# Own-row products undivided with 64 columns stationary, the halves of the array on different output columns; norms on 128 partitions

## The edit

- Only dk and xT, xr (and the probabilities of mix_x) are still divided. Every other chunk is used as it came, in float32: 64 own rows are the stationary operand, and two matmuls, one on each half of the array's output columns, take different 256 columns of the chunk. The host orders the columns of these weights for it. `wo` and `down` chunks are cut as 256 input rows by 1024 columns and fill 128 partitions x 512.
- Scores, z, memory scores and memory mixing take one undivided product instead of three passes.
- Transposes of own-row blocks are two instead of four, and no halves are added.
- Eleven slots of 8 KB at first, 15 after the last scores and 17 after mix_x; a slot for each chunk is chosen by when it comes free.
- The norms work on 128 partitions x 512; the statistics of the two halves of a row are joined by two small matmuls (`lnstat`). Their parameters come as two rows and are spread by matmuls (`lnrow`).
- The bias band is fetched once for 64 partitions and copied to the others by VectorE.
- The square of the MLP moves from GpSimd to ScalarE, the convolution from GpSimd to VectorE. The order of the blocks changes.

```diff
-RAW = 7
-HI = 4
+SLOTS = 11
...
+chunk up0 0
+chunk up0 1; stage up0
+chunk up1 0; fold up0
...
+chunk down7 0
+chunk down7 1; norm2; lnstat 1
...
+OPENED_BY = [("scores", HEADS - 1)] * 4 + [("mix_x", 7)] * 2
...
-            def two_pass(dst, lhs_hl, rhs, start, stop):
-                if len(rhs) == 1:
-                    return pe.matmul(dst, lhs_hl.bitcast(F32), rhs[0], start=start, stop=stop)
-                pe.matmul(dst, lhs_hl, rhs[0], start=start, stop=False)
-                return pe.matmul(dst, lhs_hl, rhs[1], start=False, stop=stop)
+            def column_halves(dst, stationary, moving, start, stop):
+                for a in range(2):
+                    mm = pe.matmul(dst[a * T:(a + 1) * T], stationary[a], moving[a], start=start, stop=stop)
+                return mm
...
-                            mm = two_pass(a[:], lhs[:, kk, :], cols(k, 0, NB), start, stop)
+                        mm = column_halves(dst[:, 0:HB], st, [w[:, k * NB + a * HB:k * NB + (a + 1) * HB] for a in range(2)],
+                                           start, stop and not conv)
+                        if conv:
+                            ends = xo[:, kk, TH - 32:TH]
+                            for f in range(4):
+                                at_col = k * NB + (0, 2, 1, 3)[f] * P
+                                mm = pe.matmul(dst[32 * f:32 * f + 32, HB:HB + P], ends, w[:, at_col:at_col + P], start=False,
+                                               stop=stop)
...
-                    for i in range(4):
-                        src = stage[b % 2][:, i * P:(i + 1) * P]
-                        if name[:2] == "up":
-                            mm = pe.matmul(t[:, i * T:(i + 1) * T], src, fold[:], start=True, stop=True)
-                        else:
-                            mm = pe.transpose(t[:, i * P:(i + 1) * P], src, ident[:])
+                    for i in range(2):
+                        mm = pe.transpose(t[:, i * P:(i + 1) * P], stage_of(("stage", s[1]))[:, i * P:(i + 1) * P], ident)
...
-                    mm = three_pass(t[:], (q_hi[:, h, :], q_lo[:, h, :]), (kT_hi[:, h % 4, :], kT_lo[:, h % 4, :]), True, True)
+                    pe.matmul(t[:], q_bd[:, i, :], kT[:, i, :], start=True, stop=True).then_inc(turn_done, 1)
...
+            for g in range(2):
+                src = bass.AP(bias_rows.tensor, 4 * g * BIAS_ROW, [[1, T], [BIAS_ROW, 4], [1, S]])
+                pool.dma_start(band[0:T, 4 * g:4 * g + 4, :], src).then_inc(band_loaded[g], 16)
...
+                dve.bn_stats(stats, rows[:]).then_inc(ln_step, 1)
+                dve.bn_aggr(mean_var, stats).then_inc(mv_ready, 1)
+                dve.tensor_copy(total, bank(stat)[:, 0:4]).then_inc(bank_free(stat), 1)
...
+                    pe.matmul(t[:, 0:2], pair[0][:], mean_var, start=True, stop=True)
+                    pe.matmul(t[:, 2:4], pair[1][:], mean_var, start=True, stop=True).then_inc(turn_done, 1)
```

More of the change, by code:

```diff
@@ L37 @@
 NB = 512
+HB = NB // 2
 HEADS = 8
@@ L86 @@
[L86 to L106, removed]
@@ L155 @@
[L155 to L163, removed]
-"""
-def read_schedule(order):
-    steps = order.replace("\n    ", " ").replace("\n", ";").split(";")
+LATER = 6
+STREAM = """
+xT 0; dk0 0; xT 1; dk0 1; dq0 0; dq0 1; cc0 0; cc0 1; ch0 0; ch0 1; dk1 0; dk1 1; dq1 0; dq1 1; cc1 0; cc1 1;
@@ new lines @@
+up4 0; up4 1; down3 0; down3 1; up5 0; up5 1; down4 0; down4 1; up6 0; up6 1; down5 0; down5 1; up7 0; up7 1;
+down6 0; down6 1; down7 0; down7 1
+"""
+ORDER = """
+chunk dk0 0; split xT 1; split dk0 1; bias 0; bias 1
+chunk dk0 1; lam; kT 0; kT 1; kT 2; kT 3
+chunk dq0 0
+chunk dq0 1; stage dq0
+chunk cc0 0; fold dq0; band 0; split dk1 0; split dk1 1
+chunk cc0 1; stage cc0; scores 0; exp 0; diag 0
+chunk ch0 0; scores 1; exp 1; diag 1; turn_p 0
+chunk ch0 1; stage ch0; scores 2; exp 2; diag 2; turn_p 1; band 1
@@ new lines @@
+chunk dk1 0; conv_turn 0; scores 3; exp 3; diag 3; turn_p 2
+chunk dk1 1; conv 0; turn_p 3; kT 4; kT 5; kT 6; kT 7
+chunk dq1 0
+chunk dq1 1; stage dq1
+chunk cc1 0; fold dq1
+chunk cc1 1; stage cc1; scores 4; exp 4; diag 4
+chunk ch1 0; scores 5; exp 5; diag 5; turn_p 4
+chunk ch1 1; stage ch1; split xr 0; scores 6; exp 6; diag 6; turn_p 5
+chunk cb0 0; conv_turn 1; split xr 1; scores 7; exp 7; diag 7; turn_p 6; conv 1
+chunk cb0 1; stage cb0; turn_p 7
+chunk cb1 0; fold cb0; mix_x 0
+chunk cb1 1; stage cb1; mix_x 1
@@ new lines @@
+chunk gl0 0; fold cb1
+chunk gl0 1; stage gl0; mix_x 2
+chunk gl1 0; fold gl0
+chunk gl1 1; stage gl1; mix_x 3
+chunk mq0 0; fold gl1
+chunk mq0 1; stage mq0; mix_x 4
+chunk mq1 0; fold mq0
+chunk mq1 1; stage mq1; mix_x 5
+chunk mk0 0; fold mq1; z_stage 0 0; mix_x 6
+chunk mk1 0; z_fold 0 0; z_stage 1 0; mix_x 7
+chunk mk0 1; z_fold 1 0; z_stage 0 1
+chunk mk1 1; z_fold 0 1; z_stage 1 1
+chunk gl2 0; z_fold 1 1; m_scores 0
+chunk gl2 1; stage gl2; m_scores 1
+chunk dv0 0; fold gl2; m_turn 0
+chunk dv1 0; m_turn 1; mix_mem 0
@@ new lines @@
+chunk dv0 1; stage dv0; mix_mem 1
+chunk dv1 1; stage dv1; mix_mem 2
+chunk gl3 0; att_turn 0; mix_mem 3
+chunk gl3 1; stage gl3; att_turn 1
+chunk out0_0 0; fold gl3
+chunk out0_0 1; stage out0_0
+chunk out0_1 0; fold out0_0; lnrow 0
+chunk out0_1 1; stage out0_1; lnrow 1
+chunk gl4 0; fold out0_1
+chunk gl4 1; stage gl4; lnrow 2
+chunk mv0 0; fold gl4; lnrow 3
+chunk mv0 1; stage mv0
+chunk mv1 0; fold mv0
+chunk mv1 1; stage mv1
+chunk gl5 0; fold mv1
+chunk gl5 1; stage gl5
+chunk out1_0 0; fold gl5
@@ new lines @@
+chunk out1_0 1; stage out1_0
+chunk out1_1 0; fold out1_0
+chunk out1_1 1; stage out1_1
+chunk out2_0 0; fold out1_1
+chunk out2_0 1; stage out2_0
+chunk out2_1 0; fold out2_0
+chunk out2_1 1; stage out2_1; ax; pairs
+chunk wo0 0; fold out2_1
+chunk wo0 1
+chunk wo1 0
+chunk wo1 1; norm1; lnstat 0; turn_x1
+chunk up0 0
+chunk up0 1; stage up0
+chunk up1 0; fold up0
+chunk up1 1; stage up1
+chunk down0 0; fold up1
+chunk down0 1
+chunk up2 0
+chunk up2 1; stage up2
+chunk down1 0; fold up2
+chunk down1 1
@@ new lines, with read_steps @@
+chunk up3 0
+chunk up3 1; stage up3
+chunk down2 0; fold up3
+chunk down2 1
+chunk up4 0
+chunk up4 1; stage up4
+chunk down3 0; fold up4
+chunk down3 1
+chunk up5 0
+chunk up5 1; stage up5
+chunk down4 0; fold up5
+chunk down4 1
+chunk up6 0
+chunk up6 1; stage up6
+chunk down5 0; fold up6
+chunk down5 1
+chunk up7 0
+chunk up7 1; stage up7
+chunk down6 0; fold up7
+chunk down6 1
+chunk down7 0
+chunk down7 1; norm2; lnstat 1
+"""
+def read_steps(text):
+    steps = text.replace("\n", ";").split(";")
@@ L180 @@
[L180 to L192, removed]
-def raw_slots():
-    queue, slots, before = [(i, None) for i in range(RAW)], [], []
-    for c in range(len(CHUNKS)):
-        slot, last = (RAW + JOIN.index(c), None) if c in JOIN else queue.pop(0)
+LAST = len(CHUNKS) - 1
@@ new lines @@
+assert CHUNKS[LAST] == ("down7", 1)
+W_CHUNKS = [s[1:] for s in SCHEDULE if s[0] == "chunk"]
+W_NO = {s: i for i, s in enumerate(W_CHUNKS)}
+assert sorted(W_CHUNKS) == sorted(s for s in CHUNKS if s[0] not in SPECIAL)
+DIVIDED = CHUNKS[:FIRST] + [s[1:] for s in SCHEDULE if s[0] == "split"]
+W_HI = [s for s in DIVIDED if s[0][:2] == "dk"]
+ACC_BLOCKS = [s[0] for s in W_CHUNKS if s[1] == 0 and s[0][:2] not in ("dk", "mk") and s[0][:4] != "down" and s[0] != "wo1"]
+ACC_NO = {b: i for i, b in enumerate(ACC_BLOCKS)}
@@ new lines @@
+STAGES = [s for s in SCHEDULE if s[0] == "z_stage" or s[0] == "stage" and ("fold", s[1]) in SCHEDULE]
+STAGE_NO = {s: i for i, s in enumerate(STAGES)}
+TURN_KINDS = ("bias", "fold", "scores", "conv_turn", "turn_p", "att_turn", "z_fold", "m_scores", "m_turn", "turn_x1",
+              "lnrow", "lnstat")
+TURN_JOBS = [s for s in SCHEDULE if s[0] in TURN_KINDS]
+TURN_NO = {s: i for i, s in enumerate(TURN_JOBS)}
+PART_STEPS = [s for s in SCHEDULE if s[0] in ("mix_x", "mix_mem") or s[0] == "chunk" and s[1][:2] in ("dk", "mk")]
@@ new lines, in part_banks, with part_use, gone @@
+def part_banks(step):
+    if step[0] == "mix_x":
+        return (step[1] % 4,)
+    if step[0] == "mix_mem":
+        return (step[1],)
+    if step[1][:2] == "mk":
+        return (2 * step[2] + int(step[1][2]),)
+    return (0, 1, 2, 3) if step[2] == 0 else ()
+def part_use(step, bank):
+    return sum(bank in part_banks(s) for s in PART_STEPS[:PART_STEPS.index(step)])
+def gone(chunk):
+    special = {"xT": ("chunk", "dk1", 1), "xr": ("mix_x", 7), "mT": ("m_scores", 1), "mr": ("mix_mem", 3)}
+    return SCHEDULE.index(special.get(chunk[0], ("chunk", *chunk)))
@@ L200, in raw_slots @@
+OPENED_BY = [("scores", HEADS - 1)] * 4 + [("mix_x", 7)] * 2
+def raw_slots():
+    free = [(-1, slot, None) for slot in range(SLOTS)]
+    free += [(SCHEDULE.index(step), SLOTS + i, step) for i, step in enumerate(OPENED_BY)]
+    slots, before = [], []
+    for chunk in CHUNKS:
+        free.sort()
+        _, slot, step = free.pop(0)
         slots.append(slot)
-        before.append(last)
-        queue.append((slot, c))
+        before.append(step)
```

(129 more changed lines are left out.)

1340 lines of the change are left out of this document (502 added, 838 removed).

## What the kernel has to compute

```python
def token_mix(x, mem, ...):                        # x is 512 x 1024
    c_h, c_b, c_c, dq, dk, dv, mq, gl = split(x @ w_in)     # ten blocks of 1024 columns
    out_a = (c_b * depthwise_conv3(c_c * c_h)) @ w_conv_out
    # differential attention, 8 heads, two score maps of 64 each, T5 bias by distance
    p = softmax(q1 k1' / 8 + bias) - lam * softmax(q2 k2' / 8 + bias)
    out_b = (rms_norm(p @ v) * (1 - lam_init)) @ w_diff_out
    mk, mv = split(mem @ w_mem_kv)                 # 4 heads of 256
    out_c = (softmax(mq mk' / 16) @ mv) @ w_mem_out
    ga, gb, gc = split(sigmoid(gl + b_gate))
    return (ga * out_a + gb * out_b + gc * out_c) @ w_o
x = layer_norm(2 ** 0.25 * x + token_mix(x))
x = layer_norm(2 ** 0.25 * x + square(relu(x @ w_mlp1)) @ w_mlp2)
```

## Baseline

| | before |
|---|---|
| median of three runs | 380.08 us (379.7, 380.08, 383.67) |
| profiled execution, span of its slowest core | 381.4 us |
| spans of the eight cores | 365.1 to 381.4 us |
| busy PE, DVE, ACT, POOL | 332.2, 274.1, 237.8, 31.4 us |
| moved by DMA | 111.50 MB, mean 292 GB/s |

### Its profile

The page is one execution under the profiler, slowest core; times in us unless marked ns, Lnnn a source line. Parts: engine busy times, 40 slices in busy tenths (PEclk is TensorE's granted clock), DMA queues, the critical chain, the costliest instruction groups (busy, mean ns, idle before and its releaser), DMA issues.

```text
span 381.4 us, 4244 instructions; the slowest of 8 cores (365.1 to 381.4 us)
## 1 busy us (share of the span) xinstructions
PE 332.2 (87%) x1576; PEld 252.8 (66%) x1576; DVE 274.1 (72%) x275; ACT 237.8 (62%) x273; POOL 31.4 (8%) x33
## 2 busy tenths in 40 slices
PE   3948999999989999997899999866749979999991
PEld 2826867777666888876766688735527865886850
DVE  2258698655999936557676969854898992877956
ACT  3446586545769566485779578743739963876801
POOL 2000100130050000000000000000000240241200
PEclk9998999999999999998999999996976887888886
DMA  7999899895899999969999999999999999999401
GB/s 177 250 342 343 247 317 314 282 270 155 261 322 334 332 347 351 335 250 298 300 336 335 338 346 342 268 334 333 339 342 351 336 346 348 336 330 330 150 0 28
DMA packets 18035, 111.50 MB, mean 292 GB/s; under 512 B 2616, under 2 KB 2872, under 8 KB 5280
## 3 DMA queue, kind: packets, MB, share of 16 engines
q1 hardware_dynamic: 17248, 107.82, 85.1%
q0 software_dynamic: 768, 3.43, 4.0%
HBM read 110.96 MB, written 0.28 MB: 292 GB/s over the span
## 4 chain that ended last, share of the span: by engine, by line
PE 43%; DVE 14%; DMA 12%; ACT 8%; issue 2%; SPq 0%; DVEq 0%; ACTq 0%
DMA raw<-stream 12%; PE acc L1065 8%; PE acc L1066 8%; DVE w_lo L781 6%; ACT w_hi L584 4%; PE part L1065 4%; PE part L1066 3%; PE part L1056 3%; PE part L1058 3%; PE part L1057 3%; PE part L1064 3%; PE acc L1064 2%; PE turn L1205 1%; PE turn L1207 1%; PE part L1148 1%
## 5 line engine op out<-in xcount | busy, mean ns | idle before, releaser
L781 DVE TENSOR_TENSOR w_lo<-raw,w_hi 128x2048 fp32r<-128x2048 f32 x81 | 184.8, 2307 | 54.1 <-ACT w_hi L584 53.9
L584 ACT ACTIVATE w_hi<-raw 128x2048 fp32r<-128x2048 f32 x81 | 153.3, 1911 | 35.6 <-DMA raw<-stream 16.8
L1065 PE MATMUL acc<-w_hi,x_hl 128*128 128x512 f32 x152 | 66.2, 436 | 5.9 <-DVE x_lo L891 3.1
L1066 PE MATMUL acc<-w_lo,x_hl 128*128 128x512 f32 x152 | 63.7, 419 | 0.0
L1065 PEld LDWEIGHTS acc<-w_hi,x_hl 128*128 128x128 f32 x152 | 31.6, 208 | 14.3 <-issue 4.0
L1066 PEld LDWEIGHTS acc<-w_lo,x_hl 128*128 128x128 f32 x152 | 31.6, 208 | 6.8 <-issue 0.6
L1056 PE MATMUL part<-xT_hi,w_hi 128*128 128x512 f32 x64 | 26.3, 412 | 7.0 <-DVE w_lo L786 6.6
L600 ACT ACTIVATE stage<-acc 128x512 f32<-128x512 f32 x28 | 16.5, 590 | 16.5 <-PE acc L1066 13.4
L1058 PE MATMUL part<-xT_hi,w_lo 128*128 128x512 f32 x64 | 25.9, 404 | 0.0
L1057 PE MATMUL part<-xT_lo,w_hi 128*128 128x512 f32 x64 | 25.9, 404 | 0.0
L558 POOL TENSOR_TENSOR hs<-relu 128x256 f32<-128x256 f32 x8 | 16.5, 2068 | 106.1 <-ACT relu L633 106.1
(11 more groups left out here) (206 smaller groups left out, 566.5 us busy)
## 6 DMA issues: line engine op xcount, KB each, us to landing
raw<-stream SPq DMA_DIRECT2D x99, 1024.0 KB, 14.6
raw<-stream SPq DMA_DIRECT2D x12, 256.0 KB, 7.7
band<-bias_rows POOLq DMA_DIRECT2D x4, 512.0 KB, 7.8
ln_sb<-ln_rows POOLq DMA_DIRECT2D x1, 1024.0 KB, 14.6
xo_raw<-xo SPq DMA_DIRECT2D x1, 264.0 KB, 12.0
rows<-x_rows POOLq DMA_DIRECT2D x1, 256.0 KB, 9.0
out<-rows SPq DMA_DIRECT2D x2, 128.0 KB, 2.3
lam_in<-lam_p SPq DMA_DIRECT2D x1, 128.0 KB, 7.7
```

The costliest lines, as they stand in the source:

```text
L584: act.activation(dest, raw[SLOT[c]][:], ACT.Copy).then_inc(hi_ready, 1)
L781: dve.tensor_tensor(lo, raw[SLOT[c]][:], hi.bitcast(F32), ALU.subtract).then_inc(lo_ready, 1)
L1065: pe.matmul(dst, lhs_hl, rhs[0], start=start, stop=False)
L1066: return pe.matmul(dst, lhs_hl, rhs[1], start=False, stop=stop)
```

## Forecast, written ahead of the run

DMA was taken to bound nearly the whole kernel: 316 us for 102 chunks, 4 for band and small transfers, 5 for the start and 8 of stall end the stream near 333; 9 behind it give 342 us, range 332 to 357.

## Timing with the edit

Faster: a run takes 3.4% less time than it did.

| | before | after |
|---|---|---|
| median | 379.89 us (4 runs) | 366.86 us (4 runs) |
| ratio | | 0.9657, 95% interval 0.9603 to 0.9712 |
| span of the slowest core, profiled execution | 381.4 us | 363.5 us (cores 5 and 6) |
| moved by DMA | 111.50 MB, mean 292 GB/s | 109.55 MB, mean 301 GB/s |
| busy PE, DVE, ACT | 332.2, 274.1, 237.8 us | 325.3, 70.8, 65.5 us |

The kernel is 3.4% faster where 10% was forecast. One of the four executions of the changed kernel took 380.5 us, with cores 6 and 7 at a mean granted clock of 0.89, and ratios and differences in this document leave such executions out. The profiled execution of the kernel before is one of its longer ones: its slowest core took 381.4 us and its cores 376.8 us on average, where in thirteen later executions the slowest core took 377.2 to 379.9 us and the average was 373.5 us.

A forecast was written before the change was run, and what follows sets the result against it.

The forecast's parts named there:

- the freed engines: ScalarE and VectorE: forecast to lose about 80 of 102 divisions, so that DMA bounds nearly the whole kernel.
- 8 us of stalled stream: At the dk chunks and mix_x: the slots fill, and the stream of weights was estimated to stall 8 us.
- each such chunk at 1.9: Own-row chunks: TensorE needs about 1.9 us each, below the 3.1 us of transfer at 338 GB/s.
- the slow start: Start of the kernel, where DMA is slower: 5 us added to the sum.
- The two products on different column halves run at once: Own-row chunks: matmuls on different output columns pair; the strongest opposing case, no pairing at 256 columns, meant about 455 us.
- forecast 338: Stream of weights: 1.05 MB chunks move at 338 GB/s, 3.1 us each, 316 us for 102 chunks.
- forecast 9: End of the kernel: one short chunk, one norm on 128 partitions and the 1.9 us store take 9 us.
- The 19 us that the prediction read there before: Kernel before: the stream was read as ending near 362 us, some 19 us before the end of the span.
- The direction was right: Whole kernel: faster by over 1% at 0.95, within 1% at 0.02, slower by over 1% at 0.03.

## Looking back

### Why the prediction was wrong in size

The kernel took 366.9 us where 342 was forecast and 379.9 was the time before. The main cause is a hole in the stream of weights, 20 us of lost transfer while TensorE works through the second group of keys with all slots full: with 14.5 us of TensorE's products taken out of that group the kernel took 352.7 us, 14.1 less. The hole took away most of what the freed engines should have given.

**The step that failed: "8 us of stalled stream".** The prediction took the stream to be held up for 8 us while TensorE works through the keys and the mixing of x, an estimate without a working; the records show 20 us of lost transfer between 73 and 100 us, with the rate down to 47, 116 and 111 GB/s. Eleven slots were full when TensorE came to the second group of keys. It stood there for 25 us, and the queue of the transfers got a slot at 82.0 us and the next at 95.0. At the mixing of x (133 to 180 us) the stream hardly stalled: it kept 324 GB/s in 100 to 150 and 343 in 150 to 190 us, in the second with TensorE busy all of the time. Two runs show that this hole sets the end. With two of the three passes of the second group's products left out the kernel took 352.7 us, 14.1 less for 14.5 us of TensorE. With eight slots instead of eleven, and the same work, it took 378.5 us, nearly all of the gain lost. TensorE came late to these keys. It had waited for other engines (7.1 us for the second weight chunk of the first keys and its division, 4.1 us for a small operand of the attention that was queued behind divisions of chunks that had not landed). And a chunk of the convolution took 3.76 us with the small extra products for the columns at the edges, where the prediction had priced each such chunk at 1.9, below the 3.1 us of its transfer. How much each of these adds to the hole is open: with the divisions moved back TensorE left the keys 0.6 us earlier and the kernel took 365.6 us, 1.3 less and within the intervals, as the next wait in the same queue, 2.7 us, took the place of the first; with seven of eight of the extra products left out it left them 2.6 us earlier and the kernel took 363.1 us, in one execution on another chip.

**The start was mis-sized too.** The prediction allowed 5 us for the slow start. The first six slices ran at 170 to 315 GB/s and lost 10 us against 340. Of the 25 us that the forecast was off, the hole is 12 and the start 5; 3 more are the time above the span of the slowest core, which the sum left out, and the other 5 are spread.

**Where the 13 us that were won came from.** Before, the mean core needed 18.6 us from the last landing to the end, now 8.6; of 15.9 us of mean span between the two profiled executions 10.0 are there and 5.8 in an earlier end of the stream. The profiled execution of the kernel before is a long one, so in its usual executions the two parts are nearer to equal (an estimated 6.7 and 5.8 us). Before, TensorE ran behind the stream in the MLP: seven of eight cores had a granted clock of 0.79 to 0.91 from 290 to 345 us and TensorE busy for 51 to 54 of 55 us. The one core at 1.00 ended at 365.1 us, the others at 376.4 to 381.4. After, TensorE needs 39 to 42 of 55 us at a clock of 0.97 to 1.00 and 49 to 51 at 0.81, so that either clock keeps up. Leaving out one of two products in the kernel before's MLP, alone, cut the time behind the stream to 13.1 us and the total by 5.8 us, in two executions of each; without VectorE's division too it was 13.0, and 0.9915 of the time, 3.2 us less. So 3.2 to 5.8 of the 13 us are shown to come of relieving TensorE, and these runs may show too little of it, since less work went with a lower granted clock (0.923 against 0.949). The norm on 128 partitions gives 1.7 us (8.6 to 6.9 us from the last product to the end, by the traces). What the rest comes of was not isolated.

**What held.** The two products on different column halves run at once: a chunk takes 1.88 us of TensorE, forecast 1.9; with both on one half in the MLP the kernel took 398.2 us. The Trainium skill, TensorE: Matmul & The Clock Gate, Part 3 on packing small matmuls, says that small matmuls put on different tiles of the array run concurrently; this case agrees, 1.88 us for a chunk against 3.4 on one half. From 100 us on the stream ran at 324 to 343 GB/s, forecast 338. Behind it stood 8.6 us, forecast 9. The 19 us that the prediction read there before are 21.1 on that core by the DMA records, since its stream ended at 360.2 us and not near 362. The direction was right.

**The average fooled.** In all, the stream moved 311 GB/s up to its end both before and after. Against 340 GB/s the mean core lost 31 us of transfer in both kernels: before, 10 of them in 70 to 104 us and 7 in 104 to 190, after, 19 and 2. The old gaps were traded for one large one, and the stream ended 5.8 us earlier with 1.95 MB less to move, which at 311 GB/s are 6.3 us. The band's second fetch and the broadcast norm rows are 2 MB by the issue lists; that they account for the earlier end is arithmetic, not a run.

### What to carry to other kernels

Where a ring of buffers feeds TensorE, compare, chunk by chunk, when the stream would have filled the ring with when TensorE will have passed the chunk that frees the next slot: a heavy stretch early in the program opens a hole that no later slack closes, since the stream bounds everything after it. Here three slots fewer cost 11.6 us, and 14.5 us of TensorE's work in the stretch cost 14.1. Read every core, not only the slowest: the one core with full clock, 11 us ahead of the next, hinted at how much the kernel's end hung on TensorE. It is a hint and not a measurement: taking a product away from TensorE there won 3.2 to 5.8 us. And before a queued wait is removed, look at what stands behind it in the same queue, since here the next wait, 2.7 us after one of 4.1, took most of the gain.

### What the hardware showed that was not expected

- Matmuls of different column halves do not keep the program's order of start. With eight records of one half issued before eight of the other, the second eight started 0.64 us before the last of the first (288.04 against 288.68 us, read from two series of starts, each 0.216 us apart); a down record started at 288.96 us while three up records ahead of it in the program started at 289.17, 289.38 and 289.60. Issuing the halves apart cost 2.6 us in one execution, not the 30 expected. The Trainium skill, TensorE: Matmul & The Clock Gate, Part 3, "What overlaps and what doesn't", says that matmuls start and end strictly in program order; here the measured starts differ, and the measurement decides.
- The granted clock in the same stretch of one execution was 1.00 on some cores and 0.79 to 0.82 on others (core 4 against cores 0 to 3 before; cores 0 to 5, at 0.97 to 1.00, against 6 and 7 after). In the kernel before 16.2 to 21.5 us stood behind the stream on the cores with less clock and 11.5 us on core 4, after the change 8.4 to 9.3 us on all.
- After TensorE had idled 4.1 us, eight small products took 1.94 us instead of 1.00. The granted clock was 0.50, the lower of its two levels, in 64 to 68 us, and 1.00 in 68 to 72 us, where the old pace was back.
- Less work for TensorE went with a lower granted clock. With one product of each pair in the MLP and most of VectorE's division there left out, the mean over the cores was 0.923 in eight executions; for the whole kernel on the same chip it was 0.949 in seven.
